# Smaller table steps, mixer steps every seven blocks, weights cast over three passes, causal masks by matmul

## The chip, the cores and the metric

The kernel runs on the 8 cores of one Trainium2 chip. Core n works on batch n // 2 and on one half of that batch's tokens for everything that is split by half; the keys, values and mixer inputs of the whole sequence are computed by both cores of a pair. The metric is device microseconds of the slowest core. Engines are named as in the profile: PE is TensorE, DVE VectorE, ACT ScalarE, POOL GpSimd and SP SyncE. DMAs are issued by SP (queue q1) and by POOL (queue q0), and both queues are served by the core's 16 DMA engines.

## The reference

One transformer layer on x[4, 4096, 1024]:

```python
x = x + 0.5 * swiglu(rms_norm(x, ffn1_norm), w_gate, w_up, w_down)      # d_ff 2752
z = rms_norm(x, mix_norm) @ w_in          # c_q 384, c_kv 256, k_rope 64, u 512
y_mla = causal attention of 4 heads, 128 + 64 wide, rms-normed q and k, rope
y_ssm = S5 mixer of u: 32 groups, 64 complex states, then gelu and a gated linear unit
x = x + concat(norm(y_mla), norm(y_ssm)) @ w_o
x = x + cross-attention to 256 memory tokens
x = x + 0.5 * swiglu(rms_norm(x, ffn2_norm), ...)
```

The S5 mixer is computed in blocks of tokens with tables of powers of the complex decay `exp(lambda dt)`; the tables are made on the chip from 12 small parameter arrays.

## The kernel before, in words

**Stage A** is eight passes of FFN1 over 512 tokens each. A pass has 22 "gu" steps f (8 gate matmuls L347, 8 up matmuls L353, `sil` on ACT L377, `act` = up times sil on DVE L389) and then 8 "down" steps (22 matmuls each, L366). A gate of step f waits for `act` of step f - 2, since four PSUM banks are passed round. Between these steps `order_a()` puts the side work of the chunk of the pass before: the projections of `w_in`, norms, keys, queries and values. In passes 2 to 5 it also puts the S5 table work of chunk p - 2, by `table_sides(c)`: each entry is a gu step and its items, such as `t_coef` (coefficients), `t_pow` (products of powers, L878 to L892 on DVE, cast to bf16 on ACT, L787 and L790), `t_rot` (angles) and `t_fir` (a matmul that waits for the last cast). Every engine walks the same list and runs its own part of each item in order. The next chunk's statistics (`sq1`, ACT L681; `n1sum`, PE L542) end the gu part.

**Weights.** A wgu tile is [128, 2048] bf16 (0.52 MB; 22 a pass, the last one half), a wd tile [128, 2816] bf16 (0.72 MB; 8 a pass); there are 6 and 3 slots. In pass 0 POOL casts each tile from the f32 input by DMA (L1168, L1174), and SP stores the bf16 tile to DRAM (`wguB`, `wdB`; L1108, L1126). Passes 1 to 7 load the stored tiles through SP (L411, L422). Behind the tiles of pass 0 in POOL's queue come `w_in`, `w_ukv` and `w_uq` (3.9 MB in bf16, L1186 to L1188); `w_xkv` (2.1 MB, L1179) comes near its start. In passes 1 to 5 `cast2` (L1216) casts FFN2's weights from DRAM to DRAM in 30 pieces. The positions of a chunk (`posi`, L1160) are loaded by SP behind six tile loads.

**Stage C** is causal attention in 160 blocks, with one software pipeline: scores of block n + 1 (L1395 and L1398), exp of both heads on ACT (L1511), on 64 of the blocks a mask product on DVE (L1564 for the triangle, L1567 for a block that only one half of the cores keeps), then the products with V (L1419) and the row sums (L1423). The S5 mixer of four chunks is hung on the blocks by `mixer_sides()` from the table `CB`: per chunk four groups q4 with z (L1457, on PSUM bank 7), scan, turn, and eight y steps (L1470, L1474, bank 7 too), whose results DVE copies to `yev` (L1622). SP stores a chunk's `yev` by 64 small DMAs (`store_y`, L1304), behind the 17 loads of the next chunk's tables (`load_second`: TZ, L1329, and CA). There is one `yev`, so that the first copy of chunk c waits until all 64 stores of chunk c - 1 have landed. POOL rearranges u (L1348) and makes the rotation tables (`turns`, L1364 to L1372). **Stage D** is the output projection, cross-attention and FFN2 in four passes.

The first lines of `mixer_sides()` and of the wait named last read:

```python
for q4 in range(4):
    out.setdefault(CB[c] + 2 * q4, []).append(("z", c, q4))
...
for g in range(8):
    out.setdefault(CB[c] + 9 + 2 * g, []).append(("y", c, g))
```

Of the kernel before, what the change touches and what calls it, by code (L numbers as in the profile page):

```python
# [17 lines left out]
NF = 22  # L18
# [23 lines left out]
CB = [22, 52, 82, 112]  # L42
# [83 lines left out]
def table_sides(c):  # L126

    out = {7: [("t_dt", c)], 8: [("t_red", c)], 9: [("t_coef", c, "i")], 10: [("t_pow", c, "i", 0)], 11: [("t_pow", c, "i", 1)],
           12: [("t_pow", c, "i", 2)], 13: [("t_pow", c, "i", 3)], 14: [("t_coef", c, "o")], 15: [("t_pow", c, "o", 0)],
           16: [("t_pow", c, "o", 1)], 17: [("t_pow", c, "o", 2)], 18: [("t_pow", c, "o", 3)], 19: [("t_fir", c), ("t_rot", c)], 20: [("t_strip", c)]}  # L130
    return out


def mixer_sides():

    out = {}
    for c in range(4):
        for q4 in range(4):
            out.setdefault(CB[c] + 2 * q4, []).append(("z", c, q4))
            out.setdefault(CB[c] + 2 * q4 + 1, []).append(("scan", c, q4))  # L140
            out.setdefault(CB[c] + 2 * q4 + 2, []).append(("turn", c, q4))
        for g in range(8):
            out.setdefault(CB[c] + 9 + 2 * g, []).append(("y", c, g))
    return out


def order_a():
    out = [("sq1", 0, k) for k in range(8)] + [("n1sum", 0), ("h", 0)]
    piece = 0
    for c in range(8):  # L150
# [8 lines left out]
        for f in range(NF):  # L159
            out.append(("gu", c, f))  # L160
            out += late.get(f, []) + gu.get(f, []) + tables.get(f, [])
            if c < 7 and f >= 14:
                out.append(("sq1", c + 1, f - 14))
            if c and f % 5 == 4 and piece < 30:
                out.append(("cast2", c, f, piece))
                piece += 1
        if c < 7:
            out += [("n1sum", c + 1), ("h", c + 1)]
        for d in range(8):
            out.append(("down", c, d))  # L170
            out += dn.get(d, [])
            if c and d in (1, 5) and piece < 30:
                out.append(("cast2", c, NF - 1, piece))
                piece += 1
# [69 lines left out]
def emit(nc, known, stack):  # L244
# [155 lines left out]
    def load_wgu(e, w, sc, i):  # L400
# [4 lines left out]
        if i >= NS:  # L405
            w.wait_ge(*w.at("up", 8 * sc + (i - NS) // NF, (i - NS) % NF))
            if sc == 0 and i - NS < NF:
                w.wait_ge(*w.at("wgu_st", i - NS))
# [121 lines left out]
    def a_pe(e, w):  # L530
        hs = F["hs"]
        for it in order_a():
# [126 lines left out]
    def a_act(e, w):  # L659
        hs = F["hs"]  # L660
        for it in order_a():
# [76 lines left out]
            elif kind == "kn":  # L738
                h = it[2]
                w.wait_ge(*w.at(*it, "p"))  # L740
                if c:
                    w.wait_ge(*w.at("ksum", c - 1, h, "ss"))
                e.activation(out=knsq[:, h, :], in_=bank(it), func=AF.Square).then_inc(*ACs.up("knsq", c, h))
# [8 lines left out]
            elif kind == "q":  # L752
# [4 lines left out]
                elif c:  # L757
                    w.wait_ge(*w.at("qsum", c - 1, 1, "ss"))
                e.activation(out=qsq[:, h % 2, 0, :], in_=bank(it)[:, 0:256], func=AF.Square).then_inc(*ACs.up())
# [5 lines left out]
            elif kind == "t_dt":  # L765
                w.wait_ge(*w.at("mixc", c))
                for s, nm in (("i", "ldt_in"), ("o", "ldt_out")):
                    e.activation(out=TS["dt" + s][:, :], in_=mx_(nm), func=AF.Exp).then_inc(*ACs.up(*it))
                w.wait_ge(*w.at("t_lrdt", c))
                for s in "io":  # L770
                    e.activation(out=TS["dec" + s][:, :], in_=TS["lrdt" + s][:, :], func=AF.Exp).then_inc(*ACs.up())
                e.activation(out=RL[:, 4 * c:4 * c + 4], in_=TS["lrdto"][:, :], func=AF.Exp, scale=float(L)).then_inc(*ACs.up("RL", c))
            elif kind == "t_red":
                w.wait_ge(*w.at(*it))
                for s in "io":
                    e.activation(out=TS["rs" + s][:, :], in_=TS["rs" + s][:, :], func=AF.Sin).then_inc(*ACs.up())
                    e.activation(out=TS["rc" + s][:, :], in_=TS["rc" + s][:, :], func=AF.Sin, bias=hpi[:, :]).then_inc(*ACs.up("t_lam", c))
            elif kind == "t_rot":
                w.wait_ge(*w.at("rot_s", c))
                e.activation(out=rot_s, in_=rred, func=AF.Sin).then_inc(*ACs.up("rot_sin", c))  # L780
                w.wait_ge(*w.at("rot_c", c))
                e.activation(out=rot_c, in_=rred, func=AF.Sin, bias=hpi[:, :]).then_inc(*ACs.up("rotc", c))
            elif kind == "t_pow":
                s, b = it[2], it[3]
                w.wait_ge(*w.at("v4", c, s, b))
                if s == "i":
                    e.copy(out=L1b[:, 4 * b:4 * b + 4, :, :].rearrange("p k z s -> p z k s"), in_=V4[b % 2][:, :, :, :]).then_inc(*ACs.up("l1", c, b))  # L787
# [47 lines left out]
    def coef_dve(e, w, c, s, lr, li, br, bi, bb):  # L835
# [7 lines left out]
        tt(ar, dec, cs, ALU.mult)  # L843
        tt(ai, dec, sn, ALU.mult)
        tt(den, lr, lr, ALU.mult)
        tt(t, li, li, ALU.mult)
        tt(den, den, t, ALU.add)
        w.wait_ge(*DVs.last())
        e.reciprocal(out=den, in_=den).then_inc(*DVs.up())
        e.tensor_scalar(out=nr, in0=ar, scalar1=-1.0, scalar2=None, op0=ALU.add).then_inc(*DVs.up())  # L850
        tt(cr, nr, lr, ALU.mult)
        tt(t, ai, li, ALU.mult)
        tt(cr, cr, t, ALU.add)
        tt(cr, cr, den, ALU.mult)
        tt(ci, ai, lr, ALU.mult)
        tt(t, nr, li, ALU.mult)
        tt(ci, ci, t, ALU.subtract)
        tt(ci, ci, den, ALU.mult)
# [35 lines left out]
    def a_dve(e, w):  # L894
# [7 lines left out]
        for it in order_a():  # L902
# [55 lines left out]
            elif kind == "ckvn":  # L958
# [4 lines left out]
                if 1 <= c < 5:  # L963
                    for k in ends_t(c - 1):
                        w.wait_ge(*w.at(*k))
# [15 lines left out]
            elif kind == "kno":  # L981
# [6 lines left out]
                w.wait_ge(*w.at("krr", c))  # L988
                e.scalar_tensor_tensor(out=KnN[:, h, :], in0=bank(("kn", c, h)), scalar=cst("g_kn"), in1=r, op0=ALU.mult, op1=ALU.mult
# [4 lines left out]
            elif kind == "qo":  # L994
# [5 lines left out]
                if c:  # L1000
                    w.wait_ge(*w.at("st_q", c - 1))
                w.wait_ge(*DVs.last())
# [10 lines left out]
            elif kind == "t_dt":  # L1013
                w.wait_ge(*w.at(*it))
                for s, a in (("i", "are_in"), ("o", "are_out")):
                    e.tensor_tensor(out=TS["lrdt" + s][:, :], in0=mx_(a), in1=TS["dt" + s][:, :], op=ALU.mult).then_inc(*DVs.up("t_lrdt", c))
            elif kind == "t_red":
                for s, b in (("i", "aim_in"), ("o", "aim_out")):
                    dt, lidt, rs, rc, k = [TS[nm + s][:, :] for nm in ("dt", "lidt", "rs", "rc", "k")]
                    e.tensor_tensor(out=lidt, in0=mx_(b), in1=dt, op=ALU.mult).then_inc(*DVs.up())  # L1020
                    for dst, shift in ((rs, 0.0), (rc, math.pi / 2)):
                        reduce_dve(e, w, dst, lidt, k, shift, it)
            elif kind == "t_coef":
                s = it[2]
                w.wait_ge(*w.at("t_lam", c))
                if s == "i":
                    coef_dve(e, w, c, s, mx_("are_in"), mx_("aim_in"), mx_("bre_in"), mx_("bim_in"), V4[0][:, :, 0, :])
                else:
                    coef_dve(e, w, c, s, mx_("are_out"), mx_("aim_out"), mx_("bre_out"), mx_("bim_out"), bbo[:, :, :])
                    w.wait_ge(*DVs.last())  # L1030
                    w.wait_ge(*w.at("l1", c, 2))
                    for z, nm in ((0, "cre_out"), (1, "cim_out")):
                        e.tensor_copy(out=V4[0][:, z, 0, :], in_=mx_(nm)).then_inc(*DVs.up())
                    for z in range(2):
                        for h in range(2):
                            e.tensor_scalar(out=Bm[:, z, :, 16 * h:16 * h + 16], in0=bbo[:, z, :].rearrange("p (q h) -> p q h", h=16),
                                            scalar1=cst("maskO", h), scalar2=None, op0=ALU.mult).then_inc(*DVs.up("bm", c))
                    e.memset(strip[:, 0:15, :], 0.0).then_inc(*DVs.up())
            elif kind == "t_rot":
# [12 lines left out]
                reduce_dve(e, w, rred, rang, rki[:, :, :], 0.0, ("rot_s", c))  # L1052
                w.wait_ge(*w.at("rot_sin", c))
                reduce_dve(e, w, rred, rang, rki[:, :, :], math.pi / 2, ("rot_c", c))
            elif kind == "t_pow":
                s, b = it[2], it[3]
                v = lambda i, k0, n: [V4[i][:, z, k0:k0 + n, :] for z in range(2)]
                if b == 0:
# [8 lines left out]
                    square_dve(e, w, AP_[1], AP_[0])  # L1067
                    times_dve(e, w, v(0, 2, 2), v(0, 0, 2), AP_[1], 2, "v4", c, s, 0)
                    square_dve(e, w, AP_[2], AP_[1])
                else:  # L1070
# [3 lines left out]
                    elif s == "o":  # L1074
                        w.wait_ge(*w.at("l1", c, 3))
# [22 lines left out]
    def a_sp(e, w):  # L1098
# [3 lines left out]
        for p in range(8):  # L1102
            for f in range(NF):
                i = p * NF + f
                if p == 0:
                    c0, n = gu_cols(f)
                    w.wait_ge(*w.at("wgu", 0, f))
                    e.dma_start(out=wguB[0][:, c0:c0 + n], in_=F["wgu"][:, f % NS, 0:n]).then_inc(*dma["wgu_out%d" % (f % NS)].up("wgu_st", f))  # L1108
                if i + NS >= NF and i + NS < 8 * NF:
# [8 lines left out]
                if f == 6 and 2 <= p < 6:  # L1118
# [1008 lines left out]
```

## Time and profile before

| what | value |
|---|---|
| runs | 2734.0, 2742.78 and 2864.98 us; median 2742.78 |
| profiled execution | 2740.41 us; span of the slowest core (7) 2738.9 us |
| spans of the eight cores | 2716.4 to 2738.9 us |
| PE, DVE, ACT, POOL busy | 2223.0 (81%), 1076.7 (39%), 894.0 (33%), 202.0 us (7%) |
| mean granted PE clock, core 7 | 0.905 |
| pass 0, pass 1 of stage A | 0 to 221.3, to 388.4 us |
| passes 2 to 5 (with tables) | 388.4 to 1125.8 us |
| passes 6 and 7 and their tail | 1125.8 to about 1511 us |
| stage C | 1520.8 to 1952.7 us |
| stage D from its first gate | 2091.0 us |

A row of the time line has the start and the length in us, the engine, the line of the kernel, the operation with its output and inputs, and in brackets the idle time in front of it with what ended that idle time. "x8" is a run of eight such instructions.

### The profile page before, as it was taken

What the parts mean: (1) busy time and instruction counts of PE and PEld (TensorE: products, weight loads), DVE (VectorE), ACT (ScalarE), POOL (GpSimd) and SP (SyncE); (2) the same over time, 40 slices, a digit from 0 to 9 for tenths busy, and PEclk for the clock granted to TensorE, in tenths of its full rate; (3) what the DMA queues carried; (4) which work ended last, traced back from release to release, by engine and by line L of the source; (5) the groups of instructions that cost most, each with busy time, mean ns of one, the idle gap of its engine ahead of it and who ended that gap; (6) DMA issues with size and microseconds to landing.
All of it is one profiled execution on the core that took longest, in us unless ns stands there. A gap on an engine that the chain in (4) does not pass through costs nothing.

```text
span 2738.9 us, 30162 instructions; the slowest of 8 cores (2716.4 to 2738.9 us)
## 1 busy us (share of the span) xinstructions
PE 2223.0 (81%) x10004; PEld 914.6 (33%) x10004; DVE 1076.7 (39%) x2198; ACT 894.0 (33%) x1490; POOL 202.0 (7%) x296
## 2 busy tenths in 40 slices
PE   5767998797897987999995377888355998999997
PEld 2323433343342332444432122222021443444443
DVE  2112245546446355424234265543143344343421
ACT  2312343332332423334234243443333233332310
POOL 1100000000000000000000353320000000000000
PEclk9978999999999998999996679898677999999999
DMA  9989655464564655545321833321532335363352
GB/s 205 217 199 227 159 160 160 124 192 111 149 188 104 175 155 141 164 147 154 102 92 39 262 84 72 84 61 17 94 123 77 96 110 175 107 189 97 108 166 84
DMA packets 158919, 367.68 MB, mean 134 GB/s; under 512 B 62896, under 2 KB 78896, under 8 KB 156464
## 3 DMA queue, kind: packets, MB, share of 16 engines
q1 hardware_dynamic: 137520, 282.12, 35.3%
q0 software_dynamic: 21248, 83.64, 14.5%
q8 instruction: 83, 1.36, 0.2%
q14 instruction: 68, 0.56, 0.1%
HBM read 343.03 MB, written 84.53 MB: 156 GB/s over the span
## 4 chain that ended last, share of the span: by engine, by line
PE 49%; DVE 16%; DMA 13%; ACT 8%; SPq 6%; issue 6%; POOL 1%; DVEq 0%; ACTq 0%; POOLq 0%
PE ps L366 12%; PE ps L347 10%; PE ps L353 8%; SPq L1304 3%; DMA wguB<-wgu 3%; DMA wgu<-i_ffn_wgu 3%; PE ps L1752 2%; DMA wdB<-wd 2%; PE ps L1419 2%; PE ps L1395 2%; DVE hs L920 1%; DVE act L389 1%; DMA mixc<-i_mixc 1%; SPq L1329 1%; ACT sil L377 1%
## 5 line engine op out<-in xcount | busy, mean ns | idle before, releaser
L347 PE MATMUL ps<-hbf,wgu 128*128 128x512 bf16 x1408 | 360.6, 402 | 109.6 <-DVE act L389 80.1
L366 PE MATMUL ps<-act,wd 128*128 128x512 bf16 (+1 forms) x1408 | 330.2, 387 | 24.1 <-DMA wd<-i_ffn_wd 24.1
L353 PE MATMUL ps<-hbf,wgu 128*128 128x512 bf16 x1344 | 326.3, 387 | 0.0
L389 DVE TENSOR_TENSOR act<-ps,sil 128x512 bf16<-128x512 f32 (+1 forms) x176 | 121.5, 690 | 412.0 <-PE ps L353 227.1
L347 PEld LDWEIGHTS ps<-hbf,wgu 128*128 128x128 bf16 x1408 | 139.6, 102 | 300.5 <-issue 175.7
L1511 ACT ACTIVATE PT<-ps 128x1024 bf16<-128x1024 f32 (+3 forms) x160 | 142.9, 894 | 265.0 <-PE ps L1398 264.8
L366 PEld LDWEIGHTS ps<-act,wd 128*128 128x128 bf16 (+1 forms) x1408 | 138.1, 99 | 215.1 <-issue 70.6
L353 PEld LDWEIGHTS ps<-hbf,wgu 128*128 128x128 bf16 x1344 | 134.4, 100 | 168.8 <-issue 24.7
L347 PE MATMUL ps<-hbf_d,wgu_d 128*128 128x512 bf16 x704 | 172.1, 389 | 14.8 <-DVE hbf_d L1919 14.8
L377 ACT ACTIVATE sil<-ps 128x512 f32<-128x512 f32 (+1 forms) x176 | 104.2, 592 | 187.5 <-PE ps L347 182.8
L366 PE MATMUL ps<-act_d,wd_d 128*128 128x512 bf16 x704 | 160.1, 380 | 0.0
L353 PE MATMUL ps<-hbf_d,wgu_d 128*128 128x512 bf16 x672 | 159.5, 380 | 0.0
L389 DVE TENSOR_TENSOR act_d<-ps,sil_d 128x512 bf16<-128x512 f32 x88 | 60.8, 697 | 205.8 <-PE ps L353 160.8
L673 ACT ACTIVATE hs<-xs 128x512 bf16<-128x512 f32 x64 | 40.3, 629 | 297.8 <-DVE xs L394 297.8
L1395 PE MATMUL ps<-Qa,Ka 128*128 128x512 bf16 (+3 forms) x320 | 96.5, 387 | 49.0 <-DMA Va<-VD 27.2
L1419 PE MATMUL ps<-PT,Va 128*128 128x512 bf16 (+3 forms) x320 | 94.7, 380 | 45.6 <-DVE PT L1567 20.2
L394 DVE SCALAR_TENSOR_TENSOR xs<-ps,xs 128x512 f32<-128x512 f32 x64 | 44.2, 691 | 184.1 <-PE ps L366 183.7
L347 PEld LDWEIGHTS ps<-hbf_d,wgu_d 128*128 128x128 bf16 x704 | 70.3, 100 | 103.3 <-issue 26.4
L366 PEld LDWEIGHTS ps<-act_d,wd_d 128*128 128x128 bf16 x704 | 67.6, 98 | 93.3 <-issue 17.6
L353 PEld LDWEIGHTS ps<-hbf_d,wgu_d 128*128 128x128 bf16 x672 | 66.0, 98 | 80.3 <-issue 2.3
L1837 ACT ACTIVATE hs_d<-xs_d 128x512 bf16<-128x512 f32 x64 | 40.3, 630 | 160.5 <-DVE xs_d L1907 160.5
L1752 PE MATMUL ps<-ycat,w_o 128*128 128x512 bf16 x256 | 67.3, 416 | 26.9 <-DVE ycat L1896 26.9
(307 smaller groups left out, 2654.1 us busy)
## 6 DMA issues: line engine op xcount, KB each, us to landing
wgu<-wguB SPq DMA_DIRECT2D x147, 512.0 KB, 4.2
wgu_d<-wguB SPq DMA_DIRECT2D x84, 512.0 KB, 3.6
wd<-wdB SPq DMA_DIRECT2D x56, 704.0 KB, 4.7
wd_d<-wdB SPq DMA_DIRECT2D x32, 704.0 KB, 4.2
xs<-i_xT SPq DMA_DIRECT2D x8, 2048.0 KB, 12.3
wgu<-i_ffn_wgu POOLq DMA_DIRECT2D x21, 512.0 KB, 18.3
wguB<-wgu SPq DMA_DIRECT2D x21, 512.0 KB, 16.6
wguB<-i_ffn_wgu POOLq DMA_DIRECT2D x21, 512.0 KB, 7.3
```

Of the source, the lines that this page charges most:

```text
L347: i = e.matmul(pg, lhsT=wt[:, k, 0:128], rhs=F["hbf"][:, k, :], start=k == 0, stop=k == 7)
L353: i = e.matmul(pu, lhsT=wt[:, k, 128:256], rhs=F["hbf"][:, k, :], start=k == 0, stop=k == 7)
L366: i = e.matmul(P[d % 4], lhsT=F["wd"][0:fs, s, f, :], rhs=F["act"][0:fs, f, :], start=f == 0, stop=f == NF - 1)
L377: e.activation(out=F["sil"][0:fs, f % 2, :], in_=P[2 * f % 4][0:fs, :], func=AF.Silu).then_inc(*ACs.up("sil", p, f))
L389: e.tensor_tensor(out=F["act"][0:fs, f, :], in0=up, in1=F["sil"][0:fs, f % 2, :], op=ALU.mult).then_inc(*DVs.up("act", p, f))
L394: e.scalar_tensor_tensor(out=x[:, d, :], in0=P[d % 4], scalar=0.5, in1=x[:, d, :], op0=ALU.mult, op1=ALU.add).then_inc(*DVs.up("res", p, d))
L673: e.activation(out=hs[:, d, :], in_=F["xs"][c % 2][:, d, :], func=AF.Square).then_inc(*ACs.up("sqx", c, d))
L1304: e.dma_start(out=yD[c, :, :, m, t, k, :].rearrange("g h j -> h g j"), in_=yev[16 * k:16 * k + 16, :, t, 32 * m:32 * m + 32]).then_inc(*dm ...
L1395: e.matmul(P[b + z][:, c0:512], lhsT=Ka[:, kb // 4, 2 * hp + z, ks], rhs=Qa[:, m % 2, 2 * hp + z, c0:512], start=True, stop=False)
L1419: e.matmul(P[4 + z][:, c0:512], lhsT=Va[:, kb, h * 128:(h + 1) * 128], rhs=PT[:, s, z, c0:512], start=i == 0, stop=i == ln - 1)
L1511: e.activation(out=PT[:, n % 4, :, c0:512], in_=PS[:, b:b + 2, c0:512], func=AF.Exp, scale=SCALE).then_inc(*ACs.up("exp", n))
L1752: i = e.matmul(b, lhsT=w_o[:, k, d * 128:(d + 1) * 128], rhs=ycat[:, k, :], start=k == 0, stop=k == 7)
```

## The change

Four edits, and what they carry with them:

1. `table_sides` spreads the table work from step 3 to step 21 in smaller items. ACT's part of each power product (`a_pow`) comes one step after DVE's (`t_pow`), as do `a_lam` and `a_rot`; Exp and Sin of the two parameter sets now alternate on ACT. The parameter load moves from step 6 to step 1, and waits that one item (`ckvn`) had for the end of the table work are spread over later items.
2. `mixer_sides` gives each group of the mixer seven blocks: z at b, scan at b + 2, turn at b + 4, its two y at b + 6 and b + 8, where b = CB[c] + 7 q4 and CB = [20, 49, 78, 107]. `load_second` and `store_y` are placed at CB[c] + 1, and the second load of queries (`load_q(1)`) is issued behind the second K/V chunk.
3. Passes 0 and 1 cast all weight tiles from f32, pass 2 the odd ones. Even tiles are stored in pass 1 and odd ones in pass 2, so that pass 0 stores none. POOL issues these casts inside `order_a`'s sequence. `w_in`, `w_ukv` and `w_uq` come in front of five of the wd casts of pass 0, `posi` of chunk 0 in front of most of SP's stores, and the second x tile at the start. `cast2` runs in passes 3 to 7.
4. A masked block's scores get two more matmuls of 128 columns (128 in all) that add -30000 to the masked entries ahead of the exp; DVE's 64 mask products go.

```diff
-CB = [22, 52, 82, 112]
+CB = [20, 49, 78, 107]
...
+    out = {3: [("a_dt", c)], 4: [("t_red", c, "i")], 5: [("t_red", c, "o"), ("a_lam", c, "i")],
+           6: [("t_coef", c, "i", 0), ("a_lam", c, "o")], 7: [("t_coef", c, "i", 1)], 8: [("t_coef", c, "i", 2)]}
+    for i, (s, b) in enumerate([("i", -1), ("i", 0), ("i", 1), ("i", 2), ("i", 3)]):
+        out.setdefault(9 + i, []).append(("t_pow", c, s, b))
+        if b >= 0:
+            out.setdefault(10 + i, []).append(("a_pow", c, s, b))
...
+            b = CB[c] + 7 * q4
+            for d, it in ((0, ("z", c, q4)), (2, ("scan", c, q4)), (4, ("turn", c, q4)), (6, ("y", c, 2 * q4)), (8, ("y", c, 2 * q4 + 1))):
+                out.setdefault(b + d, []).append(it)
...
+def from_f32(p, i):
+    return p < 2 or p == 2 and i % 2 == 1
+def stored_in(i):
+    return 1 + i % 2
...
-            if c and f % 5 == 4 and piece < 30:
+            if c >= 3 and f % 5 == 4 and piece < 30:
                 out.append(("cast2", c, f, piece))
...
+        if sc == 0 and from_f32(p, f):
+            e.dma_start(out=F["wgu"][:, s, 0:n], in_=wgu_d[0][:, c0:c0 + n]).then_inc(*dma["wgu_cast%d" % s].up("wgu", p, f))
+            return
...
-                if p == 0:
+                if p == stored_in(f):
...
             if c == 1:
                 load_un(e, w, 0)
+                load_q(e, w, 1)
...
-                if c and n == CB[c] - 4:
+                if c and n == CB[c] + 1:
                     load_second(e, w, c)
                     store_y(e, w, c - 1)
...
+                    if mask == "tri":
+                        e.matmul(o, lhsT=tri[:, :], rhs=below[:, :], start=False, stop=False)
+                    else:
+                        j = int(mask[3])
+                        e.matmul(o, lhsT=ones_bf[:, :], rhs=away[:, j:j + 1].to_broadcast([128, 128]), start=False, stop=False)
...
-                if mask == "tri":
-                    w.wait_ge(*w.at("tri"))
-                    e.tensor_tensor(out=pt, in0=pt, in1=tri[:, :].rearrange("p (o t) -> p o t", o=1).to_broadcast([128, 2, 128]), op=ALU.mult
-                                    ).then_inc(*DVs.up("pt", n))
```

Where instructions move, first on ACT in pass 2, from the last casts of the first power table (`L1b`) to the first of the second (`CAb`). `sil` belongs to a gu step, `hs` to the next chunk's statistics. Before:

```order
L787 CAST L1b<-V 128x2x4x64 [waits dve_done]
L377 ACTIVATE sil<-ps 128x512 [waits pe_done]
L787 CAST L1b<-V 128x2x4x64 [waits dve_done]
L377 ACTIVATE sil<-ps 128x512 [waits pe_done]
L681 ACTIVATE hs<-xs 128x512 [waits x_in1]
L377 ACTIVATE sil<-ps 128x512 [waits pe_done]
L790 ACTIVATE CAb<-V 128x4x4x16 [waits dve_done]
```

With the change, in the same place:

```order
L819 CAST L1b<-V 128x2x4x64 [waits dve_done]
L395 ACTIVATE sil<-ps 128x512 [waits pe_done]
L819 CAST L1b<-V 128x2x4x64 [waits dve_done]
L706 ACTIVATE hs<-xs 128x512 [waits x_in1]
L395 ACTIVATE sil<-ps 128x512 [waits pe_done]
L706 ACTIVATE hs<-xs 128x512
L395 ACTIVATE sil<-ps 128x512 [waits pe_done,dve_done]
L706 ACTIVATE hs<-xs 128x512
L395 ACTIVATE sil<-ps 128x512 [waits pe_done,dve_done]
L822 ACTIVATE CAb<-V 128x4x4x16 [waits dve_done]
```

The first cast of the second table comes three `sil` behind the last of the first one, where it was two; each cast stands one gu step later against DVE's products.

Second, DVE in stage C, from the last `yev` copy of mixer chunk 0 to the first of chunk 1, which waits for the stores (`y_out`). Before, 60 rows lie between the two; the first and the last of them are:

```order
L1626 SCALAR_TENSOR_TENSOR yev<-ps,consts,yev 128x256 [waits dve_done]
L1567 TENSOR_SCALAR PT<-PT,consts 128x2x128 [waits act_done]
L1540 COPY ymla<-ps 128x512 [waits pe_done]
...
L1614 TENSOR_TENSOR X<-z 128x255 [waits dve_done]
L1615 TENSOR_TENSOR X<-z 128x255
L1622 TENSOR_SCALAR yev<-ps,consts 128x256 [waits pe_done,y_out]
```

With the change 14 rows lie between them:

```order
L1664 SCALAR_TENSOR_TENSOR yev<-ps,consts,yev 128x256 [waits dve_done]
L1628 TENSOR_TENSOR z<-ps,cosT 128x512 [waits pe_done,pool_done,dve_done]
L1629 TENSOR_TENSOR z<-ps,sinT 128x256
...
L1652 TENSOR_TENSOR X<-z 128x255 [waits dve_done]
L1653 TENSOR_TENSOR X<-z 128x255
L1660 TENSOR_SCALAR yev<-ps,consts 128x256 [waits pe_done,y_out]
```

The last y of a chunk and the first z of the next now share a block, and the first copy that needs the stores comes six blocks later instead of sixteen.

Third, SP at the start of stage C, behind the last load of V. Before:

```order
L1270 DMA rots<-rotD 128x1024
L1311 DMA L1T<-L1D 128x2x1024
L1317 DMA U<-udD 16x2048 x16
L1329 DMA TZ<-stripD 16x8x256 x8
L1329 DMA TZ<-stripD 16x8x128 x8
L1330 DMA CA<-CAD 128x2176
L1296 DMA un<-uD 128x4096
L1378 DMA Qa<-QnD 128x4x256
```

With the change, behind the second load of V:

```order
L1304 DMA Va<-VD 128x2048
L1334 DMA un<-uD 128x4096
L1416 DMA Qa<-QnD 128x4x256
L1417 DMA QRa<-QrD 128x2x256
L1416 DMA Qa<-QnD 128x4x256
L1417 DMA QRa<-QrD 128x2x256
L1302 DMA Ka<-KnD 128x2048
```

The second pair of query loads is issued ahead of six K/V chunks and of 36 loads for the mixer that it stood behind.

## Rows read from the trace of the kernel before

**Rows 1.** Stretches of core 7; the columns are named in the first line.
```profile
core 7: us, PE busy (x) PEld busy (x) DVE busy (x) ACT busy (x) POOL busy (x), PEclk, DMA share, GB/s
0.00:221.30 221.30, 143.29 (x596) 59.68 (x596) 36.37 (x62) 54.89 (x86) 18.39 (x38) 0.88 0.96 206
221.30:388.40 167.10, 147.16 (x674) 65.73 (x674) 52.57 (x86) 51.02 (x91) 5.89 (x10) 0.94 0.69 179
388.40:517.30 128.90, 102.15 (x454) 44.37 (x453) 71.71 (x224) 43.50 (x90) 6.05 (x10) 0.94 0.51 144
883.50:941.20 57.70, 52.65 (x235) 22.57 (x234) 22.98 (x39) 19.48 (x35) 1.63 (x3) 0.94 0.60 156
1125.80:1227.00 101.20, 97.26 (x446) 44.16 (x445) 33.64 (x57) 34.62 (x63) 3.34 (x5) 0.96 0.57 169
1227.00:1279.70 52.70, 50.22 (x235) 22.03 (x234) 22.98 (x39) 19.47 (x35) 1.08 (x2) 1.00 0.38 120
1590.00:1952.70 362.70, 296.41 (x1499) 87.97 (x1498) 179.40 (x367) 154.69 (x187) 85.50 (x119) 0.88 0.28 57
```
**Rows 2.** Time line of PE, passes 0 and 1.
```profile
186.59 16.87 PE L366 MATMUL ps<-act,wd 128*128 128x512 bf16 x66 [19.01 <-DMA wd<-i_ffn_wd]
266.54 3.57 PE L347 MATMUL ps<-hbf,wgu 128*128 128x512 bf16 x8 [15.70 <-DVE act L389]
```
**Rows 3.** DMA queues from 50 to 100 us: packets, MB, share of 16 engines.
```profile
q0 software_dynamic: 1313, 4.79, 64.3%
q1 hardware_dynamic: 1461, 6.87, 37.4%
```
**Rows 4.** The same from 150 to 222 us, POOL's queue.
```profile
q0 software_dynamic: 794, 5.12, 47.2%
```
**Rows 5.** Time line of DVE, pass 1.
```profile
261.67 0.49 DVE L926 TENSOR_SCALAR ang<-posi,consts 128x512 f32<-128x512 int32 x1 [22.52 <-DMA posi<-i_pos]
```
**Rows 6.** Time line of PE, end of the gu part of pass 2.
```profile
505.98 0.63 PE L624 MATMUL ps<-CAb,Bm 128*32 128x256 bf16 x8 [5.49 <-ACT CAb L796]
...
515.63 1.89 PE L542 MATMUL ps<-hs,ones_bf 128*128 128x512 bf16 x8 [1.35 <-ACT hs L681]
```
**Rows 7.** Time line of ACT, same stretch.
```profile
489.19 0.72 ACT L790 ACTIVATE CAb<-V 128x256 bf16<-128x256 f32 x2 [12.00 <-DVE V L884]
...
517.60 1.28 ACT L524 ACT_TABLE_LOAD   x1 [2.11 <-PE ps L542]
```
**Rows 8.** Time line of PE, start of stage C.
```profile
1535.59 1.01 PE L1419 MATMUL ps<-PT,Va 128*128 128x512 bf16 x2 [6.40 <-DVE PT L1567]
...
1540.51 0.29 PE L1419 MATMUL ps<-PT,Va 128*128 128x128 bf16 x2
...
1578.94 1.01 PE L1395 MATMUL ps<-Qa,Ka 128*128 128x512 bf16 x2 [21.84 <-DMA QRa<-QrD]
```
**Rows 9.** Time line of DVE, same stretch.
```profile
1528.40 7.24 DVE L1567 TENSOR_SCALAR PT<-PT,consts 128x256 bf16<-128x256 bf16 x2 [3.56 <-ACT PT L1511]
```
**Rows 10.** Time line of POOL, same stretch.
```profile
1527.85 7.51 POOL L1348 COPY ud<-un 128x4096 bf16<-128x4096 bf16 x1 [25.98 <-DMA un<-uD]
...
1562.98 0.61 POOL L1364 TENSOR_TENSOR cosT<-rots 128x256 f32<-128x256 f32 x1 [18.55 <-DMA rots<-rotD]
```
**Rows 11.** Costliest groups of the page: busy, mean ns, idle before and its releaser.
```profile
L1419 PE MATMUL ps<-PT,Va 128*128 128x512 bf16 (+3 forms) x320 | 94.7, 380 | 45.6 <-DVE PT L1567 20.2
```
**Rows 12.** Time line of SP between mixer chunks 1 and 2.
```profile
1747.61 8.61 SPq L1329 DMA_DIRECT2D TZ<-stripD  x16
...
1756.78 31.28 SPq L1304 DMA_DIRECT2D yD<-yev  x64
```
**Rows 13.** Line L1304: who waited for its stores (us, times), and landing.
```profile
  DVE yev L1622: 23.3, 3
...
DMA to landing us min/median/max: 1.6/1.7/3.5
```

More of the change, by code:

```diff
@@ L764, in a_act @@
                 rsqrt_act(e, w, it, bank(it), rt[:, s, :], 192)
-            elif kind == "t_dt":
+            elif kind == "a_dt":
                 w.wait_ge(*w.at("mixc", c))
+                w.wait_ge(*w.at("ksum", c, 3, "ss"))
                 for s, nm in (("i", "ldt_in"), ("o", "ldt_out")):
                     e.activation(out=TS["dt" + s][:, :], in_=mx_(nm), func=AF.Exp).then_inc(*ACs.up(*it))
[L769 to L783, printed above, removed]
@@ L842, in tt @@
             e.tensor_tensor(out=o, in0=a, in1=b, op=op).then_inc(*DVs.up(*key))
[L843 to L858, printed above, removed]
+        if part == 0:
+            tt(ar, dec, cs, ALU.mult)
+            tt(ai, dec, sn, ALU.mult)
+            tt(den, lr, lr, ALU.mult)
+            tt(t, li, li, ALU.mult)
+            tt(den, den, t, ALU.add)
+            w.wait_ge(*DVs.last())
+            e.reciprocal(out=den, in_=den).then_inc(*DVs.up())
+            e.tensor_scalar(out=nr, in0=ar, scalar1=-1.0, scalar2=None, op0=ALU.add).then_inc(*DVs.up())
+            return
+        if part == 1:
+            tt(cr, nr, lr, ALU.mult)
+            tt(t, ai, li, ALU.mult)
+            tt(cr, cr, t, ALU.add)
+            tt(cr, cr, den, ALU.mult)
+            tt(ci, ai, lr, ALU.mult)
+            tt(t, nr, li, ALU.mult)
+            tt(ci, ci, t, ALU.subtract)
+            tt(ci, ci, den, ALU.mult)
+            return
         if s == "o":
@@ L1191, in a_pool @@
             c = it[1] if len(it) > 1 else None
-            if kind == "st_own":
+            if kind == "gu":
+                i = c * NF + it[2] + NS
+                if i < 8 * NF and from_f32(i // NF, i % NF):
+                    load_wgu(e, w, 0, i)
+                if c == 0 and it[2] == 8:
+                    for d in range(3):
+                        load_wd(e, w, 0, d)
+                if c == 0 and it[2] == 19:
+                    for k in ends_m:
+                        w.wait_ge(*w.at(*k))
+                    e.dma_start(out=w_in[:, :, :], in_=W["w_in"].rearrange("p (k f) -> p k f", k=8)).then_inc(*dma["win_in"].up("w_in"))
+                    e.dma_start(out=w_ukv[:, :, :], in_=W["w_ukv"].rearrange("p (k f) -> p k f", k=2)).then_inc(*dma["wukv_in"].up("w_ukv"))
+                    e.dma_start(out=w_uq[:, :, :], in_=W["w_uq"].rearrange("p (k f) -> p k f", k=3)).then_inc(*dma["wuq_in"].up("w_uq"))
+            elif kind == "down":
+                i = c * 8 + it[2] + 3
+                if i < 64 and from_f32(i // 8, i % 8):
+                    load_wd(e, w, 0, i)
+            elif kind == "st_own":
                 w.wait_ge(*w.at("res", c, 7))
@@ L1511, in c_act @@
             e.activation(out=PT[:, n % 4, :, c0:512], in_=PS[:, b:b + 2, c0:512], func=AF.Exp, scale=SCALE).then_inc(*ACs.up("exp", n))
-            if not mask:
-                ev.now[("pt", n)] = ev.now[("exp", n)]
+            ev.now[("pt", n)] = ev.now[("exp", n)]
             was = (m, 0) if hp else (m - 1, 1)
```

215 lines of the change are left out of this document (112 added, 103 removed).

## The prediction, made before the changed kernel was run

> **What bounds the kernel now.** I read the stretches first [rows 1]. A pass of stage A without table work takes 101.20 + 52.70 us; one with tables takes 128.90 in its gu part, with PE busy for 102.15 of it. Passes 0 and 1 take 221.30 and 167.10 us, at a DMA share of 0.96 in the first. So stage A has two losses that differ: in passes 0 and 1 PE waits for weights (19.01 us on one wd tile [rows 2]), in passes 2 to 5 for `act`, behind which stands ACT waiting for DVE (one cast waited 12.00 us [rows 7]). Stage C is neither: PE is busy for 296.41 of 362.70 us at a clock of 0.88 [rows 1], and its time lines show single waits: queries that come late (21.84 us), masked blocks (6.40 us) [rows 8], and `yev` behind the stores [rows 13]. Stage D and passes 6 and 7 are not touched, apart from FFN2's casts, which passes of a DMA share of 0.57 and 0.38 can carry [rows 1]; I cost those at nothing.
>
> The sum is made against the profiled execution's 2740.4 us, 2.4 under the median of the runs.
>
> **Weights, passes 0 and 1.** In the saturated stretch queue 0 wrote 4.79 MB (reading twice that) for 64.3% of 16 engines in 50 us, so 149 GB/s if nothing else ran; queue 1 moved 6.87 MB for 37.4%, 367 GB/s [rows 3]. Up to its last wd tile of pass 0 the new queue 0 carries, in MB written, 11.3 (wgu), 2.1 (`w_xkv`), 3.1 (six tiles of pass 1, ahead now), 3.9 (`w_in` and its two) and 5.8 (wd): 26.2, or 176 us. SP's 5.3 MB of inputs add 14, the last down tile 5: pass 0 ends at 195 and not 221. That is **-26**, with ends -45 (queue 0 gains more when the stores' writes are gone) and -15. In pass 1 the position load waits in front of 22.52 us of DVE's idle time [rows 5], of which PE lost 15.70, with a half-speed matmul group behind it (3.57 us against 1.89) [rows 2, 6]; it now goes out early, so -18. Against that stand 13.9 MB of casts (93 us) and some 15 MB of stores and loads (40 us): 133 us of DMA beside 149 us of PE work. It fits on the mean, not in each stretch; I take 8 back: **-10** (ends -18 and +10).
>
> One page would make pass 0 shorter: the Trainium skill, "DMA: Bandwidth & Descriptors", section Specifications, gives about 358 GB/s of HBM for one core. By that figure alone 52.4 MB of f32 and 5.3 of inputs are an estimate of 161 us, pass 0 would end near 167 and the total be 28 us lower. The rows' traffic, twice 4.79 and 6.87 MB in 50 us, is 329 GB/s [rows 3]; the sum keeps 195.
>
> **Tables, passes 2 to 5.** The gu part could fall to that of pass 6, 128.90 to 101.20: 27.7 us each [rows 1]. With ACT's casts one step behind DVE's products, ACT no longer waits within the step. What stays is the end: the last cast, the matmul behind it and the statistics still come at the end of the list, where PE waits 5.49 and 1.35 us now [rows 6], and about 2 us at half speed follow; I keep 9. DVE's own work (71.71 us busy in 128.90) fits under 101, though it bunches in the last steps. So 19 x 4 = **-76** (ends 0 and -111). `ckvn`, the first item of the down part, no longer waits for the table stores: the down part of pass 4 is 57.70 against 52.70 [rows 1]. I take **-8** for the four (0 to -20).
>
> **Stage C, start.** The 21.84 us [rows 8] go, as the queries are ahead of 36 mixer loads. Next late is the mixer: z of chunk 0 is at block 20, reached some 10 us earlier than now, and needs the rotation inputs, at POOL from 1562.98 [rows 10]. I leave 9 of the 22: **-13** (0 to -22).
>
> **Masks.** PE waited 45.6 us in front of the products with V [rows 11], mostly for DVE's masks; one took 7.24 us beside a 7.51 us copy on POOL [rows 9, 10]. Some 15 of the 45.6 stand behind `yev` [rows 13], so 31 go. 64 pairs of 128-column matmuls cost at most 0.29 each [rows 8]: +18.6. Half-speed stretches behind the removed waits, at a clock of 0.88 over 363 us [rows 1], are worth another 16: **-28** (-50 to +19, if exp is late instead).
>
> **Mixer spacing.** This is the added wait. Stores of chunk c - 1 cannot start before its last y; then SP issues 16 TZ loads (8.61 us), CA and 64 stores (31.28) and the last lands 1.7 later [rows 12, 13]: 42 us, before which `yev` of chunk c may not be written. Today sixteen blocks lie between, and DVE still waits 23.3 us in three times, 7.8 each [rows 13]; so sixteen blocks are worth 34 us, 2.1 each. With six blocks, 13 us are covered and 29 are not, three times: 87, less the 23.3 of today, +64; PE stops with it, since the next z (one block later) needs bank 7, which `yev` has not read, and restarts at half speed: **+68** (+45 to +85).
>
> **Sum:** -26 - 10 - 76 - 8 - 13 - 28 + 68 = -93. 2740.4 - 93 = **2647 us**.
>
> **Rivals.**
> - *Table waits stay.* ACT and DVE still wait for each other step by step, now also for Exp and Sin taking turns, four more table loads of 1.28 us [rows 7] a pass. Then a pass gains 6, not 19: 2647 + 52 = 2699. For it: DVE's work is unchanged. Against: no item now needs the other engine in its own step. 0.14.
> - *The cast queue has its own pace* (slower). Place: queue 0 from 0 to the end of pass 1, which must bring 26.2 + 13.9 = 40.1 MB where it brought 20. At 96 GB/s, what it got in 50 us [rows 3], if the removed stores give it nothing, pass 0 ends at 278, pass 1 needs its 149 behind that, and the total is 2722. At the 71 GB/s of the down part, 5.12 MB in 72 us [rows 4], both passes take 570 us, not 352, and the total is 2865. It ends slower than before where the pace is under some 91 GB/s. For it: both stretches are the queue's own, and nothing in the trace shows it faster. Against: in the first it shared the engines with the stores, and in the second POOL waited for slots. 0.11.
> - *The store chain is wholly bare*: blocks in front of z stop as well, none of the 13 us is cover: +39, 2686. For it: DVE, which waits in order, also copies attention's sums. 0.12.
> - *More of the gain is real*: tables gain all 27.7 (-35), pass 0 ends at 180 by the 329 GB/s (-15): 2597. Or the stores are hidden after all (six blocks that last longer): 2579. 0.13.
> - That the change doesn't do what it says is excluded for order: the rows moved as told.
>
> **How the numbers follow.** The forecast's case has 0.50, with a range of its own of 2610 to 2690. The range **2585 to 2705** adds most of the first, third and fourth rival; left out are the slower pace and the far ends. The measurement tells 2% from no change, so 2688 and 2798 are the limits. Faster: 0.47 of the forecast's case, 0.13, 0.06 of the bare chain and 0.02 of the first rival: 0.68. Slower: 0.08 of the cast pace, and 0.02 of mishaps added up: 0.10. Between: 0.22.
>
> **What would show it.** Pass 1's first gate at 190 to 205 us; pass 2's at 345 to 360; gu parts of passes 2 to 5 of 106 to 114 us; no DMA wait near 1557; no PE wait on DVE in front of products with V; three PE waits of 25 to 34 us at z of chunks 1 to 3, ended by `yev`. The forecast is wrong if gu parts stay near 125, if pass 0 ends after 220, or if those three waits are missing or twice as long.

## The result

The changed kernel takes 2631.78 us (median; its undisturbed runs 2628.65 to 2632.64) against 2738.39 us: a ratio of 0.9617, 95% interval 0.9578 to 0.9655. That is faster by 106.6 us; the forecast was 2647 us, faster by 93. In the fourth run one die showed a granted clock of 0.79 where the other had 0.92, and the run took 2892.86 us; runs and dies in that state are left out below, and "undisturbed" means the others. On an undisturbed die the median span of a core is 2615 to 2626 us with the change and 2714 to 2731 before. The profiled execution is 2632.64 us, its slowest core is core 1 (span 2631.1).

The stretches of core 1 with the change: start and end, length, busy time of each engine, clock, DMA share, GB/s. They answer to [rows 1]; pass 0, pass 1, the gu part of pass 2, the down part of pass 6, and stage C from its first score to its last product with V.

```profile
0.00:197.75 197.75, 135.78 (x597) 59.54 (x597) 36.34 (x62) 54.95 (x86) 22.64 (x46) 0.88 0.97 175
197.75:345.96 148.21, 142.91 (x674) 64.91 (x674) 52.33 (x86) 51.53 (x91) 16.51 (x30) 1.00 0.92 194
345.96:454.72 108.76, 97.48 (x454) 44.10 (x452) 71.13 (x224) 49.35 (x94) 7.55 (x13) 0.96 0.79 212
1094.80:1147.40 52.60, 50.11 (x234) 21.98 (x233) 22.91 (x39) 19.50 (x35) 1.62 (x3) 1.00 0.62 144
1385.30:1831.80 446.50, 323.98 (x1770) 107.88 (x1770) 173.70 (x318) 169.40 (x208) 130.10 (x164) 0.85 0.34 83
```

Pass 0 ends at 197.75 instead of 221.30, pass 1 takes 148.21 instead of 167.10, and a gu part with tables 108.76 instead of 128.90 with the same work on VectorE (71.13 and 71.71 us). Stage C is what got worse: 446.50 us on this core. Measured in the same way it took 418 us on core 7 before, from 1520.8 to 1938.9; the 1952.7 in the table of the kernel before is the end of the last norm, 14 us later.

The time line of TensorE shows where it stands now (start, length, operation, idle time before it and what ended it). The rows answer to [rows 2], [rows 6] and [rows 8]:

```profile
170.60 27.21 PE L384 MATMUL ps<-act,wd 128*128 128x512 bf16 x110 [25.34 <-DMA wd<-i_ffn_wd]
...
451.36 3.57 PE L567 MATMUL ps<-hs,ones_bf 128*128 128x512 bf16 x8 [6.01 <-ACT hs L706]
...
1436.94 1.07 PE L1504 MATMUL ps<-U,L1T 128*64 128x256 bf16 x8 [16.26 <-DMA U<-udD]
...
1558.88 1.87 PE L1453 MATMUL ps<-ysq,ones_bf 128*128 128x512 bf16 x4 [25.56 <-DVE yev L1664]
...
1655.36 1.07 PE L1504 MATMUL ps<-U,L1T 128*64 128x256 bf16 x8 [28.25 <-DVE yev L1664]
...
1748.04 1.07 PE L1504 MATMUL ps<-U,L1T 128*64 128x256 bf16 x8 [26.75 <-DVE yev L1664]
```

The three waits of 25.56, 28.25 and 26.75 us are the mixer chunks that stand behind the stores of the chunk before. The first shows up at a sum of squares (L1453), which also uses PSUM bank 7. Their cause is on SP and VectorE, as in [rows 12] and [rows 13]: the 64 stores, and the list of waits (engine, line, what for; us in all, times, longest).

```profile
1522.64 33.73 SPq L1342 DMA_DIRECT2D yD<-yev  x64
```

```profile
DVE yev L1660 <- DMA yD<-yev: 94.0, 3, 33.2
```

The masks' place in the list of costly groups, against [rows 11]: the 45.6 us of idle time in front of the products with V are 5.9.

```profile
L1466 PE MATMUL ps<-PT,Va 128*128 128x512 bf16 (+3 forms) x320 | 91.0, 365 | 5.9 <-ACT PT L1558 4.7
```

Added up, from core 7 before to core 1 now: passes 0 and 1 -42.5 us, the four gu parts with tables -82.6 (518.2 to 435.6), their down parts -6, passes 6 and 7 -3, the way into stage C -1.5, stage C +28.5, what follows it -1: -108 in all, as the spans of these two cores say.

### The profile page after: what moved, and what is told of

It is laid out like the page before. It is cut to its first block, busy times and chain, and to the rows that moved or that the text cites. A ratio compares the mean times of both kernels' runs of the same rounds, so it can differ in the third digit from the quotient of the medians.

```text
span 2631.1 us, 30293 instructions; the slowest of 8 cores (2611.9 to 2631.1 us)
## 1 busy us (share of the span) xinstructions
PE 2174.1 (83%) x10132; PEld 921.0 (35%) x10132; DVE 1055.4 (40%) x2136; ACT 919.2 (35%) x1506; POOL 229.5 (9%) x341
## 4 chain that ended last, share of the span: by engine, by line
PE 61%; DVE 14%; ACT 7%; DMA 6%; SPq 5%; issue 5%; POOL 1%; DVEq 0%; ACTq 0%; POOLq 0%
PE ps L384 13%; PE ps L365 12%; PE ps L371 11%; SPq L1342 3%; PE ps L1790 2%; PE ps L592 2%; PE ps L1466 2%; PE ps L1433 2%; DMA wgu<-i_ffn_wgu 2%; DVE hs L956 2%; DVE hbf L949 1%; DMA wd<-i_ffn_wd 1%; DMA xqf<-yD 1%; PE ps L1470 1%; PE ps L1804 1%
## 5 line engine op out<-in xcount | busy, mean ns | idle before, releaser
L365 PE MATMUL ps<-hbf,wgu 128*128 128x512 bf16 x1408 | 338.8, 384 | 22.2 <-DVE act L407 7.5
L384 PE MATMUL ps<-act,wd 128*128 128x512 bf16 (+1 forms) x1408 | 326.2, 384 | 25.4 <-DMA wd<-i_ffn_wd 25.3
L371 PE MATMUL ps<-hbf,wgu 128*128 128x512 bf16 x1344 | 320.6, 382 | 0.0
```

The source lines that it names most:

```text
L365: i = e.matmul(pg, lhsT=wt[:, k, 0:128], rhs=F["hbf"][:, k, :], start=k == 0, stop=k == 7)
L371: i = e.matmul(pu, lhsT=wt[:, k, 128:256], rhs=F["hbf"][:, k, :], start=k == 0, stop=k == 7)
L384: i = e.matmul(P[d % 4], lhsT=F["wd"][0:fs, s, f, :], rhs=F["act"][0:fs, f, :], start=f == 0, stop=f == NF - 1)
```

## The experiments

Each experiment edits the changed kernel. For stage C I give the time from the first score to the last product with V as the median of the eight cores of the profiled execution: 414 us before, 441 with the change. Three experiments that leave stage C alone gave 440 to 443, so a difference of 3 us means nothing.

### Weights cast once

```diff
 def from_f32(p, i):
-    return p < 2 or p == 2 and i % 2 == 1
+    return p == 0
 def stored_in(i):
-    return 1 + i % 2
+    return 0
```

> The changed kernel, but weights are cast in pass 0 alone and all stored there, as before the change; w_in stays ahead of five wd casts and the second x tile stays early. Theory A: the gain of passes 0 and 1 comes from the casts spread over three passes: pass 0 ends near 221 and pass 1 takes about 167 again, 42 us slower than the changed kernel, 2674. Rival B: the early x tile and the order of the loads did it: within 10 us of the changed kernel, 2632 to 2642.

Measured: 2677.5 to 2695.9 us, undisturbed dies 2664 to 2675, so about 48 us slower than the changed kernel. The first gate of pass 2 is at 392 us (346 with the change, 388.4 before). The time line of its core 1, and then its queues from 0 to 242 us (packets, MB, share of 16 engines) beside those of the changed kernel from 0 to 200:

```profile
209.56 17.35 PE L384 MATMUL ps<-act,wd 128*128 128x512 bf16 x66 [37.95 <-DMA wd<-i_ffn_wd]
...
259.27 1.89 PE L574 MATMUL ps<-hs,w_in 128*128 128x512 bf16 x8 [1.31 <-DVE hs L956]
```

```profile
q0 software_dynamic: 4896, 23.07, 62.4%
q1 hardware_dynamic: 5900, 26.30, 32.4%
```

```profile
q0 software_dynamic: 6041, 27.66, 84.8%
q1 hardware_dynamic: 1152, 7.20, 11.6%
```

Theory A holds in the sum: the casts spread over three passes are worth 46 us at the first gate of pass 2. But the loss is in another place than I had put it. Pass 0 alone takes 242 us, longer than before, and pass 1 takes 150, not 167: `w_in` and the positions now land early, the wd tiles late. With the casts as before, the first gate of pass 2 comes no earlier than before: so the early position load, together with the early `w_in`, gave nothing and moved one wait to the other side of the pass. No run moves the position load alone. Per full share of the engines queue 0 wrote 163 GB/s in the changed kernel, 4.79 MB at 64.3% (149 GB/s) in [rows 3]. The Trainium skill, "DMA: Bandwidth & Descriptors", section "Issuing engines are not separate DMA queues", says that what SP and POOL issue is served by the same 16 engines; the two shares add up to 95% here and 96% there, which agrees.

### The wd tiles ahead of w_in

The cast of `w_in` moves from a gu step to a down step, behind the last wd cast:

```diff
-                if c == 0 and it[2] == 19:
+                if c == 0 and it[2] == 4:
...
```

> The changed kernel with w_in, w_ukv and w_uq behind the last wd cast of pass 0 in POOL's queue instead of ahead of five of them. Theory A: TensorE's wait for the fourth wd tile of pass 0 (25.3 us) is the 3.9 MB written by these three at about 149 GB/s (26 us) ahead of it: the wait falls to 0 to 6 us, w_in comes some 20 us later but still close to its first use, and the kernel is about 15 us faster, 2617. Rival B: the stretch is bound by all the bytes that pass 1's first steps need: what the wd tiles win, the first projection of pass 1 waits for: 2627 to 2640.

Measured: 2622.2 to 2630.2 us in three runs and 2657.6 in a fourth, ratio to before 0.9622 (0.9532 to 0.9713), that of the changed kernel. TensorE of core 3:

```profile
145.16 19.89 PE L384 MATMUL ps<-act,wd 128*128 128x512 bf16 x88 [1.28 <-DMA wd<-i_ffn_wd]
...
204.75 3.20 PE L365 MATMUL ps<-hbf,wgu 128*128 128x512 bf16 x8 [4.28 <-DMA wgu<-i_ffn_wgu]
```

The wait of 25.3 us falls to 1.28, as theory A had it, and pass 0 ends at 171; but then seven gates of pass 1 wait for their casts, 13 us in all, and its gu part takes 114.5 us, not 95.4. The first gate of pass 2 moves from 345 to 341 (medians of the eight cores). Rival B is right: the 16 DMA engines are busy for 0.99 of pass 0 and 0.93 of pass 1 on this core, so that until then the bytes set the pace, and the order mostly chooses where TensorE stands.

### Table casts in the step of their products

```diff
-            out.setdefault(10 + i, []).append(("a_pow", c, s, b))
+            out.setdefault(9 + i, []).append(("a_pow", c, s, b))
...
-        out.setdefault(17 + b, []).append(("a_pow", c, "o", b))
+        out.setdefault(16 + b, []).append(("a_pow", c, "o", b))
```

> The changed kernel with ScalarE's casts of the power tables back in the gu step of the products that they cast (the smaller steps, their earlier start and the alternation of Exp and Sin stay). Theory A: the shift by one step is what took the waits away: the gu parts of passes 2 to 5 go from 109 us back to about 122, the kernel to about 2684. Rival B: it was the spreading over more steps, and the shift adds nothing: gu parts within 2 us of 109, the kernel within 10 us of 2632.

Measured: 2673.1 to 2677.4 us, ratio to before 0.9771 (0.9741 to 0.9801), some 41 us slower than the changed kernel on undisturbed dies. A gu part with tables takes 118.4 to 118.8 us:

```profile
344.71:463.13 118.42, 98.59 (x445) 44.16 (x452) 71.74 (x224) 48.75 (x94) 7.73 (x13) 0.93 0.73 197
```

ScalarE, in that kernel and then in the changed one, before the first and the second cast of the second power table:

```profile
435.75 0.72 ACT L822 ACTIVATE CAb<-V 128x256 bf16<-128x256 f32 x2 [9.87 <-DVE V L920]
...
440.76 0.72 ACT L822 ACTIVATE CAb<-V 128x256 bf16<-128x256 f32 x2 [3.29 <-DVE V L920]
```

```profile
434.09 0.72 ACT L822 ACTIVATE CAb<-V 128x256 bf16<-128x256 f32 x2 [4.27 <-DVE V L920]
...
438.06 0.72 ACT L822 ACTIVATE CAb<-V 128x256 bf16<-128x256 f32 x2 [2.25 <-DVE V L920]
```

Neither theory is right alone. Of the 20.6 us that a pass won, the shift by one step makes 9.7; the other half is left, by difference, for the rest of the first edit (smaller items over more steps, their earlier start, Exp and Sin in turn), which no run takes apart. The shift shows in the waits for VectorE: 12.00 us before the first cast in [rows 7], 9.87 with the smaller steps, 4.27 with the shift too. A wait of 1.3 to 2.3 us stays in front of each later cast, since VectorE is busy for 18.30 of the 21 us from 425 to 446. But VectorE now takes 3.0 us for one round of products and `act`, less than the 3.45 us of a gu step, and TensorE stops only once in that stretch, for 1.75 us.

### The mixer table of before

```diff
-CB = [20, 49, 78, 107]
+CB = [22, 52, 82, 112]
...
-                if c and n == CB[c] + 1:
+                if c and n == CB[c] - 4:
```

(with the loops of `mixer_sides` and the other load places of before)

> The changed kernel with the mixer table and the load places of before. Theory A: sixteen blocks again stand between two chunks, the three waits of 81 us in all fall to about 24, the early z of chunk 0 moves two blocks: 55 us faster, 2577. Rival B: the bunched steps cost as much in waits on VectorE (z, turn) as the wider spacing costs behind the stores: within 10 us, 2622 to 2642.

Measured: 2584.0 and 2609.9 us in its undisturbed runs; undisturbed dies 2573 to 2579, some 46 us faster than the changed kernel. Stage C takes 394.5 us. The mixer table, as it stands in the change, costs 46.5 us: theory A. Its waits on TensorE are of other kinds (core 5; what waits for what, us in all, times, longest):

```profile
PE ps L1506 <- DVE z L1632: 23.3, 7, 11.9
PE ps L1519 <- DVE yev L1666: 16.7, 4, 10.0
```

Bunched z steps wait for VectorE's rotation of the one before, 32 us a core with all lines counted; with seven blocks for each they wait 4. The wider spacing does win that, and loses more behind the stores: waits ended by `yev` rise from 17 to 94 us a core, and all waits of TensorE in stage C from 70 to 121.

### Masks on VectorE, with either mixer table

The two mask matmuls of a block are left out, and VectorE multiplies PT by the triangle or the selector behind the exp, as before the change:

```diff
-            if mask:
-                w.wait_ge(*w.at("masks"))
...
+            if mask:
+                w.wait_ge(*w.at("exp", n))
...
```

> The changed kernel with the masks back on VectorE and without the 128 mask matmuls. Theory A: 31 us of waits in front of the products with V return, 18 of matmuls go, some 16 of half speed return: +28, 2660. Rival B: with stores' waits three times 27 us long, masked blocks queue behind the yev copy on VectorE, but TensorE stands there anyway, and the rest is hidden by the wider mixer spacing: within 8 us, 2624 to 2640.

> The changed kernel with the mixer table and load places of before and with the masks on VectorE: stage C is then that of before but for the earlier load of queries. With the old mixer table alone stage C took 394 us from the first score to the last product with V (before: 414, changed: 442). Theory A: without the long waits for stores, masks by matmul are worth what the forecast said, 28 us: 422. Rival B: as with the new mixer table, where they were worth 5, the waits move to the mixer's own steps and loads: 397 to 405.

Measured with the new mixer table: 2631.8 to 2670.0 us, undisturbed dies 2620 to 2632, stage C 446.5 us: masks by matmul are worth 5.5 us there, rival B. With the old one: 2596.3 to 2620.9 us, ratio 0.9536 (0.9471 to 0.9601), stage C 407 us; they are worth 13 us, between the two expectations. The products with V wait for masks again in that kernel, 60.2 us on its slowest core:

```profile
L1459 PE MATMUL ps<-PT,Va 128*128 128x512 bf16 (+3 forms) x320 | 96.9, 387 | 60.2 <-DVE PT L1606 28.4
```

What is won there is given back at the next thing that is late. With masks by matmul and the old table, z waits for VectorE 32 us instead of 9 to 20, and all waits of TensorE in stage C fall by 7 us a core only. With the new table fewer products waited for masks to begin with, 14 to 25 us; there TensorE waits 12 to 18 us for the load of U instead of 0 to 5 and 94 for `yev` instead of 85, and all waits together stay at about 120. The 128 mask matmuls take their own time on top.

That kernel has the mixer table and the masks of before, so its 407 against 414 us is what the rest of the change is worth in stage C: 7. That is the earlier load of queries and two looser waits that came with the change (`turns` on GpSimd and the mixer's turn on VectorE now wait for one group of the chunk before, not for all four); no run parts them.

### Merged stores

```diff
-    yD = dscr("yD", [4, 8, 16, 4, 2, 8, 32], F32)
+    yD = dscr("yD", [4, 8, 16, 2, 8, 4, 32], F32)
...
-        for m in range(4):
-            for k in range(8):
-                for t in range(2):
-                    e.dma_start(out=yD[c, :, :, m, t, k, :]..., in_=yev[16 * k:16 * k + 16, :, t, 32 * m:32 * m + 32])
+        for k in range(8):
+            for t in range(2):
+                e.dma_start(out=yD[c, :, :, t, k, :, :]..., in_=yev[16 * k:16 * k + 16, :, t, :])
```

> The changed kernel, but a mixer chunk's results go out in 16 stores instead of 64 (each carries the four query blocks at once; the scratch array is laid out to suit, and stage D reads it in runs of 128 bytes). Theory A: the three waits of 26 to 28 us at the z of chunks 1 to 3 are SP's issue time, about 0.5 us a store. The chain is then 8.6 (TZ) + 0.4 (CA) + 8 + 2 = 19 us instead of 43, of which six blocks cover 13: three waits of about 6 us, some 65 us faster, 2567. Rival B: a store's time is that of its packets, so that 16 stores of four times the size take as long as 64: the three waits stay, 2632.

Measured: 2605.1 and 2628.9 us in its undisturbed runs; undisturbed dies 2577 to 2589. On core 3 the stores take 10.46 us instead of 33.73, and the waits 4.58, 7.06 and 4.61:

```profile
1513.45 10.46 SPq L1341 DMA_DIRECT2D yD<-yev  x16
```

```profile
1526.96 1.87 PE L1452 MATMUL ps<-ysq,ones_bf 128*128 128x512 bf16 x4 [4.58 <-DVE yev L1663]
...
1601.47 1.06 PE L1503 MATMUL ps<-U,L1T 128*64 128x256 bf16 x8 [7.06 <-DVE yev L1663]
```

Theory A: the chain is issue time, about half a microsecond a store. The median store takes 436 ns to issue here and 428 ns in the changed kernel, though it carries four times the bytes. Rival B is refuted in its form, a time that goes with the bytes; a time that goes with the number of packets is not, since the merged stores have runs of 512 bytes and so a quarter of the packets in all. The stores from two queues below tell that. Stage C takes 380 us, 61 less. But 13 of them go at once, since stage D now reads the mixer's results in runs of 128 bytes: four loads that took 1.76 us to issue take 32.25.

```profile
1772.82 32.25 SPq L1743 DMA_DIRECT2D xqf<-yD  x4
```

The next run split these four loads between SP's and ScalarE's queue and had the wd tiles ahead of w_in:

> The changed kernel with 16 merged stores per mixer chunk, the wd tiles ahead of w_in, and stage D's first read of the mixer results (32 us of SP's issue time with the new layout, 2 before) split between SP and ScalarE's queue. If each DMA queue takes 8 us to issue one of these reads: 16 us in all, so that from the last product with V to stage D's first gate 150 us pass and not 162. Stage C 375 to 380. With 0 to 15 us from the order of the loads: 2555 to 2575. If the time is that of the packets and not of the queue, the split gains nothing: 2567 to 2590.

Measured: 2591.0 to 2593.9 us, ratio 0.947 (0.9442 to 0.9498); stage C 381 us, and from there to stage D's first gate 165 us: the split gained nothing. Each pair of loads took 33 to 35 us to land, whichever queue issued it, so the issuing queue is not what takes the time. The runs of 128 bytes alone are not it either. In the kernel with merged stores, the same four loads in the second of stage D's four passes:

```profile
1927.70 6.23 SPq L1743 DMA_DIRECT2D xqf<-yD  x4
```

They land 5 to 6 us after their issue. What is special about the first pass is that GpSimd casts `w_o` and three other weights beside the loads: from 1770 to 1810 us its queue holds 67.3% of the DMA engines. So the 32 us belong to the small runs and this traffic together; the first pass with the casts out of the way was not tried.

### Stores from two queues

Part 0 of the stores is issued on SP, part 1 on GpSimd ahead of its rearrangement:

```diff
-            for k in range(8):
+            for k in (range(3), range(3, 8))[part]:
...
                 turns(e, w, c + 1)
+            store_y(e, w, c, 1)
```

> The changed kernel with 40 of a chunk's 64 stores issued by GpSimd's queue and 24 by SP's. Theory A: what the next chunk waits for is the time to issue 64 stores from one queue. SP then has 8.6 + 0.4 + 12, GpSimd 21 us, side by side: the chain is 23 us with the landing instead of 43, and the three waits at z of chunks 1 to 3 fall from 25 to 28 to some 10 us each: stage C from 442 to about 388, the kernel to 2570 to 2585. Rival B: the packets of 128 bytes are what takes the time: waits as before, 2632; or GpSimd's own work of the mixer (turns, rearrangement) is late: new waits on GpSimd.

Measured: 2586.9 to 2612.0 us, ratio 0.9498 (0.9431 to 0.9566); undisturbed dies 2567 to 2581. Stage C takes 394 us. On core 1 the three waits are 8.63, 12.08 and 9.67 us; theory A. The packets are the same as in the changed kernel, so what they cost in the DMA engines is not what the chain is made of. GpSimd issues its 40 in the 21 us expected, while SP issues its 24:

```profile
1521.98 12.22 SPq L1342 DMA_DIRECT2D yD<-yev  x24
```

```profile
1515.66 20.84 POOL L1342 DMA_DIRECT2D yD<-yev  x40 [4.82 <-DVE yev L1667]
```

With chunks one or two blocks further apart, the first z three blocks later and the wd tiles ahead of w_in:

```diff
-CB = [20, 49, 78, 107]
+CB = [23, 54, 85, 115]
...
-                if c and n == CB[c] + 1:
+                if c and n == CB[c] - 1:
```

> The split stores, chunks of the mixer at blocks 23, 54, 85 and 115 (31 and 30 blocks apart and not 29, the first z three blocks later), and the wd tiles ahead of w_in. If cover is what counts: eight or seven blocks cover 15 to 17 of the 23 us, the three waits are 6 us or less; z of chunk 0 finds its inputs (13 us of wait now): stage C 365 to 372, with 6 us from the order of the loads a kernel of 2545 to 2560. If chunk 3, now nine blocks later, ends behind attention, the last stores stand bare and stage D starts up to 15 us later.

Measured: 2562.7 to 2598.7 us in five undisturbed runs, ratio to before 0.9403 (0.9323 to 0.9484): the fastest of all, some 70 us ahead of the changed kernel where the dies are undisturbed (2543 to 2561). Stage C takes 371 us. The waits are still 7.69, 9.06 and 9.78 us on core 0, more than the 6 expected, and the first z still waits 9.60 for U:

```profile
1429.50 1.06 PE L1506 MATMUL ps<-U,L1T 128*64 128x256 bf16 x8 [9.60 <-DMA U<-udD]
...
1520.27 1.07 PE L1506 MATMUL ps<-U,L1T 128*64 128x256 bf16 x8 [7.69 <-DVE yev L1667]
```

The last stores do not stand bare: 147 to 154 us lie between the last product with V and stage D, as before.

## Why the prediction held, and which steps did not

- **Weights** (-26 and -10; measured -23.5 and -19, -42.5 in all). The sum by queue 0's rate held, and pass 0 ended 3 us behind the 195, though not by the path of the sum, the last wd tile and one down tile behind it: TensorE waited for the fourth wd tile, behind `w_in`, until 170.60, and the five down tiles from there took 27.21 us without a wait. The step on pass 1 was mis-sized and its reason was wrong: I counted the early position load as 18 us of its own and took 8 back. The cast-once run has this load early too, and its pass 2 starts no earlier than before; what counts up to the first gate of pass 2 is bytes, and the order of the loads is worth 4 to 6 us there (344.8 us with the change, 341.2, 338.4 and 339.4 in the three runs with the wd tiles first). The slower rival (a pace of 96 GB/s or less) is refuted: 27.66 MB in 200 us, 138 GB/s. Nor did pass 0 go by the 358 GB/s of the Trainium skill ("DMA: Bandwidth & Descriptors", Specifications), by which its end was put near 167: the rows' 149 GB/s for a full share were nearer.
- **Tables** (-76; measured -82.6). Right in size, 20.6 us a pass instead of 19; the end of the list keeps 6 us at the statistics and some 5 in small waits, for the 9 I kept. The reason was half right: the shift by one step makes 9.7 of the 20.6. The rival that ScalarE's waits stay is refuted.
- **Down parts** (-8; measured -6). Right.
- **Start of stage C** (-13; measured -7). The mechanism was right, the next late thing took over from the queries, but it was U and it took back 16.26 us and not 9 on core 1. The 7 hold two looser waits as well.
- **Masks** (-28; measured -13 with the old mixer table and -5.5 with the new). This step failed. I took 31 of the 45.6 us of idle time in front of the products as gone for good, and added 16 for half-speed stretches to it. The waits did go, 45.6 us to 5.9, but most of it came back as waits of the mixer for VectorE, for U and for the stores, which I had priced as if the blocks still ran at their old pace.
- **Mixer spacing** (+68; measured +46.5 with masks by matmul, +39 with masks on VectorE). The waits were predicted at 29 us each and are 25.56, 28.25 and 26.75. The step was mis-sized by what I left out: spaced z steps no longer wait for VectorE's rotation, 4 us against 32 (9 to 20 with masks on VectorE).

So stage C came out at +27 by three steps that missed, -13, -28 and +68, against -7, -13 and +46.5, whose sum is +26.5 (the three are steps from one kernel to the next, so they add up by their making; in another order masks are -5.5 and spacing +39). That the sum of stage C was hit is luck; the kernel's time was met within 15 us because of stage A, whose two large terms rested on stretches of the same kind of work with and without the load in question.

## What to carry to other kernels

A wait that is removed is worth only what the next late thing leaves of it: follow the same engine to its next wait before the whole idle time is booked, and price the edits of one stage one behind the other, not each against the old trace. When work is spread wider, look at what has to be drained between one round and the next; here 64 stores of half a microsecond, whose cover fell from sixteen blocks to six, cost more than the spreading won, and splitting them over two queues gave it back. Where a stretch is bound by bytes, reordering its loads moves the wait and keeps its length.

## What the runs showed of the hardware that I had not expected

- Four loads of 256 KB whose runs are 128 bytes take 32 us to issue beside GpSimd's casts of weights, which hold 67.3% of the DMA engines, and 6.23 us in a later pass; splitting them over two queues does not help, 33 to 35 us for two each. For the 64 stores with runs of the same 128 bytes a second queue does help: 40 in 20.84 us and 24 in 12.22 side by side, against 33.73 for all 64 from one.
- Queue 0 wrote 163 GB/s for a full share of the 16 engines when it ran almost alone, against 149 beside the stores: for its share of the engines it gained 9%, not more, when the stores left. What it gained besides is the share itself: from 50 to 100 us it wrote 8.31 MB with the change and 4.79 before.
